# Inversion of a unit spread over two slots, three unread matmuls instead of four, and a later head norm

**Trace summary.** The page is one execution under the profiler, slowest core; times in us unless marked ns, Lnnn a source line. Parts: engine busy times, 40 slices in busy tenths (PEclk is TensorE's granted clock), DMA queues, the critical chain, the costliest instruction groups (busy, mean ns, idle before and its releaser), DMA issues.

```text
span 2369.8 us, 41738 instructions; the slowest of 8 cores (2353.2 to 2369.8 us)
## 1 busy us (share of the span) xinstructions
PE 1965.3 (83%) x13528; PEld 1202.1 (51%) x13528; DVE 1158.6 (49%) x3089; ACT 872.5 (37%) x2078; POOL 394.3 (17%) x632
## 2 busy tenths in 40 slices
PE   2236888888888888989898885787899999999993
PEld 0123665656565656566654441243466656566662
DVE  1415667676767676666557678454321111211016
ACT  1114756565656565665524343224311000111000
POOL 0111322222232323232200000011011100101000
PEclk7557999999999999999898895798999999999997
DMA  8983443535352526353452340597477666665662
GB/s 238 150 139 54 64 89 60 96 56 95 56 97 52 98 54 96 58 89 59 82 97 50 55 72 18 117 188 131 81 122 126 99 102 104 99 104 101 98 98 107
DMA packets 109534, 222.21 MB, mean 94 GB/s; under 512 B 9584, under 2 KB 62064, under 8 KB 109328
## 3 DMA queue, kind: packets, MB, share of 16 engines
q0 software_dynamic: 46224, 167.99, 43.6%
q1 hardware_dynamic: 63104, 51.55, 9.1%
HBM read 372.61 MB, written 14.86 MB: 164 GB/s over the span
## 4 chain that ended last, share of the span: by engine, by line
PE 64%; DVE 14%; issue 9%; DMA 7%; ACT 5%; DVEq 1%; POOL 0%; another core or an unknown queue 0%; ACTq 0%; SPq 0%; POOLq 0%
PE ps_f L1610 19%; PE ps_s L1610 12%; PE ps_f L808 11%; PE ps_i L952 4%; DMA wb<-w_ada 4%; PE ps_f L792 3%; PE ps_i L956 2%; PE ps_j L964 2%; DMA x<-xT 2%; DMA wb<-w_out 2%; PE ps_s L914 1%; PE ps_s L913 1%; DVE oo L1297 1%; DVE cn L1326 1%; PE ps_s L915 1%
## 5 line engine op out<-in xcount | busy, mean ns | idle before, releaser
L808 PE MATMUL ps_f<-hT,wb 128*128 128x512 bf16 (+1 forms) x2240 | 466.2, 352 | 2.2 <-DMA wb<-w_in 2.2
L1610 PE MATMUL ps_f<-yT,wb 128*128 128x256 bf16 (+1 forms) x1536 | 262.9, 330 | 19.4 <-ACT yT L1660 11.4
L1023 ACT ACTIVATE cqp<-ps_i 128x512 fp32r<-128x512 f32 (+1 forms) x320 | 176.0, 550 | 273.2 <-PE ps_i L956 265.8
L808 PEld LDWEIGHTS ps_f<-hT,wb 128*128 128x128 bf16 x2240 | 206.4, 101 | 135.6 <-issue 28.8
L1610 PEld LDWEIGHTS ps_f<-yT,wb 128*128 128x128 bf16 x1536 | 151.0, 99 | 126.4 <-issue 33.5
L1610 PE MATMUL ps_f<-rtb,wb 128*128 128x512 bf16 (+1 forms) x1248 | 209.9, 327 | 0.0
L1728 DVE TENSOR_TENSOR rtb<-rl 128x512 bf16<-128x512 f32 (+1 forms) x128 | 66.5, 556 | 275.3 <-ACT rl L1686 275.3
L1610 PE MATMUL ps_s<-yT,wb 128*128 128x512 bf16 (+1 forms) x1024 | 179.9, 334 | 8.1 <-DMA wb<-w_out 8.1
L792 PE MATMUL ps_f<-hT,identb 128*128 128x384 bf16 x868 | 183.2, 335 | 0.0
L1568 POOL DMA_DIRECT2D wb<-w x136 | 71.8, 528 | 626.0 <-PE ps_f L1610 372.6
L1610 PEld LDWEIGHTS ps_f<-rtb,wb 128*128 128x128 bf16 x1248 | 122.1, 98 | 83.2
(11 more groups left out here) (302 smaller groups left out, 3407.2 us busy)
## 6 DMA issues: line engine op xcount, KB each, us to landing
wb<-w POOLq DMA_DIRECT2D x136, 512.0 KB, 5.2
wb<-w_ada POOLq DMA_DIRECT2D x96, 512.0 KB, 8.2
wb<-w_in POOLq DMA_DIRECT2D x56, 512.0 KB, 7.8
bc<-scr_fm SPq DMA_DIRECT2D x128, 128.0 KB, 6.5
wb<-w_out POOLq DMA_DIRECT2D x32, 512.0 KB, 12.2
x<-xT SPq DMA_DIRECT2D x4, 2560.0 KB, 40.4
st_Cn<-stgb SPq DMA_DIRECT2D x32, 128.5 KB, 3.2
st_delta<-stg SPq DMA_DIRECT2D x64, 64.0 KB, 2.0
```

The costliest lines, as they stand in the source:

```text
L808: ins = e.matmul(PS[bank][:, 0:w], wb(i)[:, kc, :], hT[:, kc, c0:c1], start=kc == 0, stop=kc == 15)
L1023: e.activation(CQP[k % 2][:, 0:w].rearrange("p a d n -> p (a d n)").bitcast(F32R), PS['i'][:, 0:256 * w], AF.Copy)._wait_ge(sem('i_mm'), 6 ...
L1610: ins = e.matmul(PS[BK[j]][:, 0:HLEN[p]], wb(i)[:, kc, :], rhs, start=first and kc == 0, stop=last and kc == 15)
```

**Timings so far.**

| | before |
|---|---|
| time, median of 3 runs | 2369.73 us (2367.76 to 2370.31) |
| the profiled execution's own time | 2371.38 us |
| its span, slowest core (core 5) | 2369.8 us (2353.2 to 2369.8 over the cores) |
| mean granted TensorE clock of that core | 0.900 |
| PE busy | 1965.3 us (83%) |
| DVE busy | 1158.6 us (49%) |
| ACT busy | 872.5 us (37%) |
| POOL busy | 394.3 us (17%) |

**Task.**

```python
kb = kc * bc[..., None]
lower = jnp.where(strict, jnp.einsum('bnhik,bnhjk->bnhij', kb, kc) * decay, 0.0)
a_mat = lower + jnp.eye(CHUNK, dtype=lower.dtype)
rhs = jnp.concatenate([vc * bc[..., None], kb * jnp.exp(gc)[..., None]], axis=-1)
sol = lax.linalg.triangular_solve(a_mat, rhs, left_side=True, lower=True, unit_diagonal=True)
u, w = sol[..., :dv], sol[..., dv:]
...
def step(s, xs):
    qg_i, kd_i, u_i, w_i, attn_i, gl_i = xs
    v_new = u_i - jnp.einsum('bhck,bhkv->bhcv', w_i, s)
    o = jnp.einsum('bhck,bhkv->bhcv', qg_i, s) + jnp.einsum('bhij,bhjv->bhiv', attn_i, v_new)
    s = s * jnp.exp(gl_i)[..., None, None] + jnp.einsum('bhck,bhcv->bhkv', kd_i, v_new)
    return s, o
...
ya = rmsnorm(oa_f + flip(oa_b), norm_a) * jax.nn.silu(ag.reshape(bn, t, H_A, DV_A).astype(f32))
```

**Patch.**

- The inversion of a unit takes two slots. Its first four squarings, one in every second step (u = 0, 2, 4, 6), stay in slot n for unit n-1; the last squaring, the last products and the right-hand sides go to u = 1, 3, 5 for unit n-2. So two units alternate. The first half keeps bank i, the second half takes bank k, which the factors of unit n (now at u = 3, with their copy at u = 4) also use; both halves use bank j.
- The scan takes unit n-3, and the units of group B come one slot later too. `att` gets a fourth buffer.
- Slots 4 to 7 have three unread matmuls in each step, and step 7 of slot 7, which had none, has three in bank f1.
- The norm of an A head's output moves from slots 2 and 3 to slots 3 to 5, that of a B head from slots 2 to 4 to slots 3 to 5.

```diff
@@ -92,9 +92,9 @@
         if it == 7:
             g += [(7, 0, 'f0', ('m', it, 0))]
     if 1 <= it <= 8:
-        g += [(3, 1, 'f2', ('ea', it - 1, 0)), (3, 5, 'f2', ('ea', it - 1, 1))]
+        g += [(5, 2, 'f2', ('ea', it - 1, 0)), (5, 4, 'f2', ('ea', it - 1, 1))]
     if it >= 9:
-        g += [(3, 1 + 2 * j, 'f2', ('eb', it - 9, j)) for j in range(4)]
+        g += [(4, 1 + 2 * j, 'f2', ('eb', it - 9, j)) for j in range(4)]
     return sorted(g, key=lambda x: x[0:2])
...
@@ -785,11 +786,15 @@
 
         it, s = n // 8, n % 8
 
-        if 0 <= it <= 6 and s >= 4 and (s, u) != (7, 7):
+        if 0 <= it <= 6 and s >= 4:
+            free = 'f0'
             if (s, u) == (4, 0):
                 e.wait_ge(sem('f0_fr'), FPOS[('m', it, 0)])
-            for kc in range(4):
-                e.matmul(PS['f0'][:, 128:512], IDB[:], hT[:, kc, 0:384], start=True, stop=True)
+            if (s, u) == (7, 7):
+                free = 'f1'
+                e.wait_ge(sem('f1_fr'), FPOS[('tk', it + 1, 0)] + 1)
+            for kc in range(3):
+                e.matmul(PS[free][:, 128:512], IDB[:], hT[:, kc, 0:384], start=True, stop=True)
         if it <= 10:
...
@@ -891,11 +896,11 @@
             for u in range(8):
                 pe_gates(e, n, u)
 
-                m, ci = n - 2, u // 4
+                m, ci = n - 3, u // 4
                 if 0 <= m < NA and u % 4 == 0:
                     c = 2 * m + ci
                     if ci == 0:
...
@@ -935,51 +941,74 @@
                         e.matmul(PDC[d][:, 0:257], KP[m % 2][po, d, :], VE[b % 2][po, ts[d], 0:257], start=True, stop=True
                                  ).then_inc(sem('dc%d' % d), 1)
 
-                m, k = n - 1, u + 1
-                if 0 <= m < NA and k <= 6:
+                m, k = n - 1, u // 2 + 1
+                if 0 <= m < NA and u % 2 == 0:
                     p = m % 2
                     if k == 1:
                         e.wait_ge(sem('mlr'), m + 1)
                         if m >= 1:
-                            e.wait_ge(sem('i_ev'), 6 * m)
+                            e.wait_ge(sem('i_ev'), 4 * m)
                         P, Q = MLR[p][:, 0], MLR[p][:, 1]
                     else:
-                        e.wait_ge(sem('i_ev'), 6 * m + k - 1)
-                        P, Q = CQP[(k - 1) % 2][:, 1], CQP[(k - 1) % 2][:, 0]
-                    R = MLR[p][:, 2] if k == 2 else CHR[(k - 1) % 2][:]
+                        e.wait_ge(sem('i_ev'), 4 * m + k - 1)
+                        P, Q = CQP[0][:, 1], CQP[0][:, 0]
                     for d in range(2):
-                        if k <= 5:
-                            ins = e.matmul(PS['i'][:, d * 128:d * 128 + 128], P[:, d, :].bitcast(F32R), Q[:, d, :].bitcast(F32R),
-                                           start=True, stop=True)
+                        e.matmul(PS['i'][:, d * 128:d * 128 + 128], P[:, d, :].bitcast(F32R), Q[:, d, :].bitcast(F32R),
+                                 start=True, stop=True)
                     for d in range(2):
-                        if k <= 4:
-                            ins = e.matmul(PS['i'][:, 256 + d * 128:384 + d * 128], Q[:, d, :].bitcast(F32R), P[:, d, :].bitcast(F32R),
-                                           start=True, stop=True)
-                    if k <= 5:
-                        ins.then_inc(sem('i_mm'), 1)
+                        ins = e.matmul(PS['i'][:, 256 + d * 128:384 + d * 128], Q[:, d, :].bitcast(F32R), P[:, d, :].bitcast(F32R),
+                                       start=True, stop=True)
+                    ins.then_inc(sem('i_mm'), 1)
                     if k >= 2:
-                        if k > 2 or m >= 1:
-                            e.wait_ge(sem('j_ev'), 6 * m + k - 2)
+                        R = MLR[p][:, 2] if k == 2 else CHR[0][:]
+                        if m >= 1:
+                            e.wait_ge(sem('jb_ev'), 3 * (m - 1) + k - 1)
+                        if k >= 3:
+                            e.wait_ge(sem('j_ev'), 3 * m + k - 2)
                         for d in range(2):
                             ins = e.matmul(PS['j'][:, d * 128:d * 128 + 128], Q[:, d, :].bitcast(F32R), R[:, d, :].bitcast(F32R),
                                            start=True, stop=True)
                         ins.then_inc(sem('j_mm'), 1)
-                if 0 <= m < NA and k == 7:
+
+                m, k = n - 2, u // 2 + 5
+                if 0 <= m < NA and u in (1, 3, 5):
                     p = m % 2
-                    e.wait_ge(sem('kbv'), m + 1)
-                    e.wait_ge(sem('i_ev'), 6 * m + 5)
-                    e.wait_ge(sem('j_ev'), 6 * m + 5)
-                    for d in range(2):
-                        ins = e.matmul(PS['i'][:, d * 128:d * 128 + 128], TTB[:, d, :], VB[p][:, d, :], start=True, stop=True)
-                    ins.then_inc(sem('i_mm'), 1)
-                    for d in range(2):
-                        ins = e.matmul(PS['j'][:, d * 128:d * 128 + 128], KBG[p][:, d, :], TTB[:, d, :], start=True, stop=True)
-                    ins.then_inc(sem('j_mm'), 1)
-
-                if 0 <= n < NA and u == 1:
+                    if k == 5:
+                        e.wait_ge(sem('i_ev'), 4 * m + 4)
+                        e.wait_ge(sem('kq_sb'), min(n, NA))
+                        if m >= 1:
+                            e.wait_ge(sem('ib_ev'), 2 * m)
+                        for d in range(2):
+                            ins = e.matmul(PS['k'][:, d * 128:d * 128 + 128], CQP[1][:, 1, d, :].bitcast(F32R), CQP[1][:, 0, d, :].bitcast(F32R),
+                                           start=True, stop=True)
+                        ins.then_inc(sem('ib_mm'), 1)
+                        e.wait_ge(sem('j_ev'), 3 * m + 3)
+                    else:
+                        e.wait_ge(sem('ib_ev'), 2 * m + 1)
+                        e.wait_ge(sem('jb_ev'), 3 * m + k - 5)
+                        if m + 1 < NA:
+                            e.wait_ge(sem('j_ev'), 3 * (m + 1) + k - 5)
+                    if k <= 6:
+                        for d in range(2):
+                            ins = e.matmul(PS['j'][:, d * 128:d * 128 + 128], CQP[1][:, 0, d, :].bitcast(F32R), CHR[1][:, d, :].bitcast(F32R),
+                                           start=True, stop=True)
+                        ins.then_inc(sem('jb_mm'), 1)
+                    else:
+                        e.wait_ge(sem('kbv'), m + 1)
+                        e.wait_ge(sem('kq_sb'), min(n + 1, NA))
+                        for d in range(2):
+                            ins = e.matmul(PS['k'][:, d * 128:d * 128 + 128], TTB[:, d, :], VB[p][:, d, :], start=True, stop=True)
+                        ins.then_inc(sem('ib_mm'), 1)
+                        for d in range(2):
+                            ins = e.matmul(PS['j'][:, d * 128:d * 128 + 128], KBG[p][:, d, :], TTB[:, d, :], start=True, stop=True)
+                        ins.then_inc(sem('jb_mm'), 1)
+
...
                         ins = e.matmul(PS['k'][:, 256 + d * 128:384 + d * 128], KN[h % 2][:, tk], QN[h % 2][:, own(ts[d])],
                                        start=True, stop=True)
                     ins.then_inc(sem('kq_ps'), 1)
-                m = n - 1
+                m = n - 2
                 if NA <= m < NU and u == 1:
                     b, ts = m // 8 - 8, tiles(m)
                     if m == NA:
-                        e.wait_ge(sem('kq_sb'), NA)
...
@@ -1017,17 +1046,23 @@
             for u in range(8):
                 act_gates(e, n, u)
 
-                m, k = n - 1, u + 1
-                if 0 <= m < NA and k <= 5:
-                    w = 2 if k <= 4 else 1
-                    e.activation(CQP[k % 2][:, 0:w].rearrange("p a d n -> p (a d n)").bitcast(F32R), PS['i'][:, 0:256 * w], AF.Copy
-                                 )._wait_ge(sem('i_mm'), 6 * m + k).then_inc(sem('i_ev'), 1)
-                if 0 <= m < NA and k == 7:
+                m, k = n - 1, u // 2 + 1
+                if 0 <= m < NA and u % 2 == 0:
+                    if 2 <= k <= 3:
+                        e.wait_ge(sem('j_mm'), 3 * m + k - 1)
+                    e.activation(CQP[k // 4][:].rearrange("p a d n -> p (a d n)").bitcast(F32R), PS['i'][:], AF.Copy
+                                 )._wait_ge(sem('i_mm'), 4 * m + k).then_inc(sem('i_ev'), 1)
+                m = n - 2
+                if 0 <= m < NA and u == 1:
+                    e.wait_ge(sem('jb_mm'), 3 * m + 1)
+                    e.activation(CQP[1][:, 0].rearrange("p d n -> p (d n)").bitcast(F32R), PS['k'][:, 0:256], AF.Copy
+                                 )._wait_ge(sem('ib_mm'), 2 * m + 1).then_inc(sem('ib_ev'), 1)
+                if 0 <= m < NA and u == 5:
                     if m >= 2:
                         for d in range(2):
                             e.wait_ge(sem('vn%d' % d), 2 * (m - 2) + 2)
-                    e.activation(UU[m % 2][:], PS['i'][:, 0:256].rearrange("p (d n) -> p d n", d=2), AF.Copy
```

(111 more changed lines are left out.)

21 lines of the change are left out of this document (10 added, 11 removed).

**Estimate beforehand.** In the A heads TensorE was taken to set the pace, busy 847.4 of 960 us at average clock 0.94. Terms of -20 - 20 - 15 + 6 = -49 us gave 2321 us, range 2280 to 2360.

**After the run.** Run time went up by 0.62%.

The changed kernel takes 2387.15 us (median of 20 runs) against 2369.94 us: it is slower, at 1.0062 times the time before (95% interval 1.0049 to 1.0075). The forecast was 2321 us. Some runs were disturbed and are some per cent longer: the ratios leave them out and the medians don't, and of one experiment only two undisturbed runs are left, both given.

The account below looks back on a forecast made before the run.

Parts of the forecast that it names:

- The inversion's waits shrink by 20 us: A heads, TensorE: with two steps per squaring, the 25.2 us idle before the squarings shrink by about 20 us.
- bank j's wait would stay: A heads, products in bank j: 10.4 us of idle time stay, as bank j alternates between two units.
- No new wait in the sum: A heads, last product in bank k: the sum -20 - 20 - 15 + 6 has no term for its wait.
- the way to 2385 us: Last product waits for bank k: TensorE could lose 0.8 us in each of 64 slots, clock lower; slower had chance 0.12.
- The fourth unread matmul is worth 20 us: Slots 4 to 7: one unread matmul less in 217 steps, 40 us of TensorE, half counted: 20 us.
- The clock gives 15 us: A heads: matmuls in step 7 of slot 7 and the norm out of slots 2 and 3 gain about 15 us.
- One more slot costs 6 us: End of the kernel: one more slot of latency, without fill, adds about 6 us.
- The average for the slowest core: Unstated step: terms counted from one profiled stretch of A heads, 231 to 1191 us, give the kernel's time; no separate size.

Follow-up runs that it names:

- one experiment: The changed kernel with ScalarE copying bank k ahead of bank i in step 4 and four unread matmuls instead of three: 2381.66 and 2384.90 us.

**Why the prediction was wrong.**

The main cause is TensorE's clock. (The A heads are 64 slots, eight to a head, each slot of eight steps.) The change did take 196 unread matmuls out, about 31 us of work. But in the A heads TensorE spent 162.4 us at the lower level instead of 99.1 (mean of the cores), which costs about 22 us at the price worked out below, and stood idle for 125.5 us instead of 113.8. On the slowest core it was 199.7 us at the lower level, where no core had more than 112.4 before. The forecast had 20 us less of work, 20 us less of waits and 15 us back from the clock.

Two things brought the clock down. One is the thinner fill: taking the fourth unread matmul out of the kernel before, and nothing else, raised the low time to 201.4 us and the time to 2397.19 us. The other is the new order: with four unread matmuls in both, it has 122.7 us of low time against 99.1, nearly the same idle time (112.6 and 113.8 us), and takes 2385.24 us. There six unread matmuls more in each of 14 places where TensorE waits took the low time to 73.0 us, the A heads from 955.9 to 941.5 us and the kernel to 2367.59 us, though they only add work and the wait for bank k stayed (43.2 us on the slowest core). With 2387.15 us for the change and 2369.94 before, that is the whole loss.

What a low stretch costs can be read from the cores of one execution. In the changed kernel the A heads take 936.3 us on the core with 121.7 us at the lower clock and 963.2 us on the one with 199.7: 26.9 / 78.0 = 0.34 us lost for each us. A line through all eight cores gives 0.35, and in the kernel before with three unread matmuls 0.34; the other kernels, most with cores that differ less, give 0.26 to 0.71, so 0.35 is an estimate. At 0.35 the 63 us more of low time are 22 us. (The Trainium skill, "TensorE: Matmul & The Clock Gate", section "HAM oscillation — how this bites in real kernels", prices throttled time at half of it; the two lines here give somewhat less.)

Point by point:

- *The inversion's waits shrink by 20 us.* They did, and by more: before the squarings 25.2 to 0.7 us, before the products in bank j 10.4 to 0.5. The step that bank j's wait would stay was wrong.
- *No new wait in the sum.* This step failed. The last product now shares bank k with the factors, and ScalarE empties it behind the copy of bank i. The prediction named this, with 0.8 us in each of 64 slots and the thinner fill lowering the clock, as the way to 2385 us, and gave a slower kernel a chance of 0.12; the trace has 52.9 us, 0.83 us a slot. With bank k copied first the wait was 32.6 us, but the scan's products waited 18 us more. The inversion's waits had only moved: with the same fill the old and the new order idle alike. The 12 us more of the changed kernel go with the fourth unread matmul, which had covered waits (126.3 us of idle time without it in the old order).
- *The fourth unread matmul is worth 20 us.* The work did go: 196 matmuls at about 0.16 us (in a row they start 0.16 us apart) are 31 us, and the busy time of TensorE in the A heads, mean length less idle, fell from 838.1 to 824.2 us. The step that failed is to count them as load alone. In the old order their loss puts 102 us more at the lower clock, 0.35 x 102 = 36 us, and adds 12.5 us of idle time: more than the 35 us of work in 217 of them, and the A heads grew by 22.7 us (so 0.35 is low there). In the new order it comes out about even: 2385.24 us with four, 2387.15 with three.
- *The clock gives 15 us, from the three matmuls in the last step of a head and from the norm moved out of slots 2 and 3.* The sign was wrong. The dip at a head's start did go: a fall began there in 48 of 48 heads (six of each core) before and in none after. Which part of the change did that was not tried. But a new fall begins around the start of slot 7 in 27 heads, and slots 7 and 0 together have 7.0 us of low time to a head instead of 6.0. The rise is in slots 1 to 4: 11.9 us to a head instead of 1.9. The norm's squares on ScalarE now stand ahead of the copy of bank k in slot 4, where TensorE waits 1.7 to 1.9 us in all 48 heads; in 47 of them the clock fell there, and before in none (with bank k copied first, 1.3 us and 16 heads). In slot 1 the new wait for bank k (0.78 us) lies close ahead of an old one for VectorE (1.15 us), and the clock falls there in 38 of 48 heads, where it never fell before. Falls in slot 5 did go (1.8 to 0.2 us); whether the norm's move ended them isn't shown.
- *One more slot costs 6 us.* The part after the A heads grew by 4.2 us, from 1141.3 to 1145.5. Nearly right.
- *The average for the slowest core.* On the mean of the cores the change is small: in the profiled executions -2.2 + 4.2 us, from 2362.5 to 2364.4; over all executions in the ratios 2368.6 us, where two series of the kernel before have 2362.0 and 2364.3. But the falls come on one core more than on another, and not always on the same: in the 16 executions of the changed kernel seven different cores were the slowest. The A heads took 947.9 to 955.1 us before and 936.3 to 963.2 us after; the 963.2 is of the slowest core, 13.5 us over the mean, and its 37 us more of low time are 13 us at 0.35. The metric is the slowest core, and it went from 2369.8 to 2383.3 us.

Even with the clock held up, by the added matmuls, the kernel only equals the one before: 104.6 us of idle time are left in the A heads where 113.8 were, and the last slot takes its 4 us. Not tried: the norm's move undone alone (the scan's results come a slot later, so it can't go all the way back), and a bank of its own for the last product.

**What to carry to other kernels.**

Before unread work is taken from an engine whose clock can fall behind waits, ask what the clock does without it: here 217 unread matmuls held off 102 us at half speed, and covered 12 us of waits besides. Look for waits that come to lie next to each other, not only at their sum, and put filler where the engine waits anyway. When a wait is removed by giving a step more time, follow the buffer that takes its place (here bank k) and the queue of the engine that empties it.

**What the runs showed of the hardware that was not expected.**

- The clock fell with no single wait longer than 1.9 us in the first seven heads of the changed kernel, on any core. There TensorE was busy 2.17 of 4 us ahead of the fall at 768 us, and 2.10 of 4 ahead of the one at 803. The Trainium skill, "TensorE: Matmul & The Clock Gate", section "A second HAM failure mode: psum-queue depth-cycling", tells of a kernel where short idle times between groups of matmuls make the clock swing; these rows agree.
- A fall can last long though TensorE is busy: from 803 to 827 us the clock stayed near 0.50 with TensorE busy 3.66 of 4 us or more in each of the stretches shown. In the kernel before no fall in the first seven heads lasted longer than 10 us on any core; in the changed kernel 16 did over the eight cores, and with three unread matmuls in the old order 61. The kernels with added matmuls in slots 1 and 3 had 37 and, with four in slots 4 to 7, 23, although their low time is less. Why some falls last 3.4 us and others over 20 is open.
- Unread matmuls placed in a wait cost next to nothing: 84 of them in 14 places, and the A heads became 3 us shorter (949.7 to 946.7). Six of 384 columns in a wait of 1.1 us took the idle time of the scan's two products there from 7.0 and 8.4 us to 1.6 and 1.5 us (with four in slots 4 to 7) and removed the falls of the clock behind them (slots 1 and 3: none in 48 heads, where 38 and 40 had one).
